# Feed-forward tile groups of 4, 10, 8 in place of 6, 8, 8, with the first down weights in two loads

### What is the reference?

```
D_MODEL = 1024; D_FF = 2816
def swiglu(h, w_in, w_out):
    gu = h @ w_in
    g, u = jnp.split(gu, 2, axis=-1)
    return (jax.nn.silu(g) * u) @ w_out

x = x + 0.5 * rmsnorm(swiglu(rmsnorm(x, f1_pre), f1_in, f1_out), f1_post)
... # projections, gated linear attention, stick-breaking attention, merge
x = x + 0.5 * rmsnorm(swiglu(rmsnorm(x, f2_pre), f2_in, f2_out), f2_post)
```

### What was edited?

The groups become 4, 10 and 8 tiles. The down product of the first group takes its weights in two loads of four D_MODEL tiles each, and its first two tiles are interleaved: both run over h tiles 0 to 2 before either reads h tile 3. In plain_end VectorE finishes the last plain tile's h before the block low parts, and block low part 2 moves behind it; ScalarE loses the split of the next weights at the start of plain_end, which is made one step earlier. What ScalarE does at the start of up1 (mix_front) moves to the fourth down tile. Buffers are enlarged or shared to make room (hold_h, kl_new on glr_all), a wait for k_stored goes ahead of one weight split far from here, and the DMA scratch of the program is set to 8192.

```diff
-GROUPS = (6, 8, 8)
-G_FIRST = (0, 6, 14)
+GROUPS = (4, 10, 8)
+G_FIRST = (0, 4, 14)
 PLAIN = GROUPS[0]
+FIRST_LOADS = 2
+PER_LOAD = KD // FIRST_LOADS
...
         @block.tensor
+            def first_down(name, ready):
+                down0 = f"{name}_down0"
+                def part(c, first, end):
+                    t, quad, use = ticket(Step(c), down0)
+                    pair, at_ = slot_pair(W0[down0] + c // PER_LOAD), c % PER_LOAD * PLAIN * P
+                    if first == 0:
+                        weights(W0[down0] + c // PER_LOAD)
+                        open_ticket(t, quad, use)
+                    for k in range(first, end):
+                        ready(k)
+                        cols = slice(at_ + k * P, at_ + (k + 1) * P)
+                        for n, (wt, act) in enumerate(((pair[0], h_hi), (pair[0], h_lo), (pair[1], h_hi))):
+                            for half in range(2):
+                                last = mm(PS[:, 4 * quad + half, 0:HALF], wt[:, cols], act[:, k, half * HALF:(half + 1) * HALF],
+                                          start=(k == 0 and n == 0), stop=(k == PLAIN - 1 and n == 2))
+                    if end == PLAIN:
+                        last.then_inc(sig["psum_full"], 1)
+                for c in range(2):
+                    part(c, 0, PLAIN - 1)
+                for c in range(2):
+                    part(c, PLAIN - 1, PLAIN)
+                for c in range(2, KD):
+                    part(c, 0, PLAIN)
...
             def ffn(name, b, first):
-                product(f"{name}_down0", KD, 1, PLAIN, H, h_tiles(first))
+                first_down(name, h_tiles(first))
...
         @block.scalar
             def plain_end(name):
                 f, up0, down0, st = int(name == "f2"), f"{name}_up0", f"{name}_down0", Step(PLAIN - 1)
-                split(st, up0, ticket(st, up0)[0])
                 for n in range(3, 6):
                     act.wait_ge(sig["a_gone"], 3 * f + n - 2)
                     block_high(f, n)
                 split(Step(0), down0, ticket(Step(0), down0)[0])
                 up_gate(up0, st)
                 up_high(up0, st)
                 block_high(f, 6)
                 act.wait_ge(sig["t_lo"], 7 * f + 4)
                 down_first(Step(0), *ticket(Step(0), down0))
...
             def ffn(name, b, after):
-                stage(f"{name}_down0", KD, down_first, first=1, follow=f"{name}_up1")
+                down0, up1 = f"{name}_down0", f"{name}_up1"
+                for c in range(1, KD):
+                    st = Step(c)
+                    if c == KD - 1:
+                        mix_begin(up1, Step(0))
+                    down_first(st, *ticket(st, down0))
+                    if c == PER_LOAD - 1:
+                        mix_front(up1, Step(0))
...
             block_high(0, 2)
-            up("f1_up0")(Step(3), *ticket(Step(3), "f1_up0"))
-            stage("f1_up0", PLAIN, up("f1_up0"), first=4, end=PLAIN - 1)
             plain_end("f1")
...
         @block.vector
             def plain_end(name, j):
                 f, up0, st = int(name == "f2"), f"{name}_up0", Step(PLAIN - 1)
                 t, quad, use = ticket(st, up0)
-                split(st, up0)
-                block_low(f, 3)
-                block_low(f, 4)
                 out_of(up0, j, st, t, quad, use)
                 product_of(up0, st, quad, use)
+                up_low(up0, st)
+                block_low(f, 2)
+                block_low(f, 3)
                 split(Step(0), f"{name}_down0")
-                up_low(up0, st)
-                block_low(f, 5)
-                block_low(f, 6)
+                for n in range(4, 7):
+                    block_low(f, n)
...
             def ffn(name, b, after):
-                stage(f"{name}_down0", KD, lambda st, t, quad, use: None, first=1, follow=f"{name}_up1")
+                full(dve, T0[f"{name}_down0"] + PER_LOAD - 1)
+                mix_front(f"{name}_up1", Step(0))
+                mix_low(f"{name}_up1", Step(0), 0)
...
             split(Step(3), "f1_up0")
             block_sum(0, 1)
-            up("f1_up0", 0)(Step(3), *ticket(Step(3), "f1_up0"))
-            stage("f1_up0", PLAIN, up("f1_up0", 0), first=4, end=PLAIN - 1)
-            block_low(0, 2)
             plain_end("f1", 0)
...
-            split_edge("f2_up0", 4)
+            split(Step(3), "f2_up0")
```

More of the change, by code:

```diff
@@ L98, in plan @@
         for n, g in enumerate(GROUPS):
-            parts += [(f"{name}_up{n}", g, g), (f"{name}_down{n}", KD, KD)]
+            parts += [(f"{name}_up{n}", g, g), (f"{name}_down{n}", KD if n else FIRST_LOADS, KD)]
         if name == "f1":
@@ L122, in build @@
     for name in ("f1", "f2"):
-        for g in GROUPS:
-            widths += [SLOT] * g + [g * P] * KD
+        for n, g in enumerate(GROUPS):
+            widths += [SLOT] * g + ([g * P] * KD if n else [PER_LOAD * g * P] * FIRST_LOADS)
         if name == "f1":
@@ L166, in build @@
         table = sb("table", [1, DEC_BATCH * N_PAGES], I32)
-        kl_new = sb("kl_new", [N_SAMPLE, P])
         decay_last = sb("decay_last", [P, 2, N_CH + DEC_BATCH])
@@ L174, in build @@
         work = sb("work", [P, 2, T])
-        glr = sb("glr", [GLA_RANK, 2, HALF])
+        glr_all = sb("glr_all", [P, 2, HALF])
+        glr = glr_all[0:GLA_RANK]
         with nc.sbuf_tensor("p_hi", [P, 2, T], F32R) as p_hi, nc.sbuf_tensor("p_lo", [P, 2, T], F32R) as p_lo:
@@ L200, in build @@
             pass
-        hold_h = sb("hold_h", [P, 24 * T])
+        hold_h = sb("hold_h", [P, 28 * T])
         def scratch(owner, at_, shape):
@@ L213, in scratch @@
             return v
+        kl_new = scratch(glr_all[:].rearrange("p a t -> p (a t)"), 0, [N_SAMPLE, P])
         work_flat = work[:].rearrange("p a t -> p (a t)")
@@ L370, in build @@
             for n in range(4):
-                PLACED[W0[name] + 4 + n] = tuple(t_[:, G_MAX * P * n:G_MAX * P * (n + 1)] for t_ in a_flat)
+                PLACED[W0[name] + 4 + n] = tuple(t_[:, GROUPS[ENDS] * P * n:GROUPS[ENDS] * P * (n + 1)] for t_ in a_flat)
         tail_flat = b_tail[:].rearrange("p a b k t -> p (a b k t)")
@@ L460, in down, with first_down @@
                 return parts
+            def first_down(name):
+                g = GROUPS[0]
+                for i in range(FIRST_LOADS):
+                    w = W0[f"{name}_down0"] + i
+                    slot, n = w % 2, PER_LOAD // 2
+                    load(w, slot, [(raw[:, slot, c * n * g * P:(c + 1) * n * g * P].rearrange("p (a n) -> p a n", a=n),
+                                    a[f"{name}_out"][PER_LOAD * i + c * n:PER_LOAD * i + (c + 1) * n, :, 0:g * P].rearrange(
+                                        "a p n -> p a n")) for c in range(2)])
             def packed(src, at_):
@@ L528, in _ @@
                         stage(f"{name}_up{n}", g, up(name, g0))
-                    stage(f"{name}_down{n}", KD, down(name, g0, g))
+                    if n:
+                        stage(f"{name}_down{n}", KD, down(name, g0, g))
+                    else:
+                        first_down(name)
                 if name == "f1":
@@ L1614, in keys_out @@
                 fn(kl_nat, PS[:, 7, :].rearrange("p (c n) -> p c n", c=N_CH), ACT.Copy)
-                fn(kl_new[:], PS[0:N_SAMPLE, 6, 64:64 + P], ACT.Copy).then_inc(sig["klt_out"], 1)
+                fn(kl_new, PS[0:N_SAMPLE, 6, 64:64 + P], ACT.Copy).then_inc(sig["klt_out"], 1)
             act.wait_ge(sig["small_in"], 32)
@@ L1788, in _ @@
             split_edge("out", 1, T0["merge"])
+            act.wait_ge(sig["k_stored"], 16)
             split_edge("out", 2, T0["merge"])
@@ L1813, in _ @@
             up("f2_up0")(Step(1), *ticket(Step(1), "f2_up0"))
-            split_edge("f2_up0", 4, T0["f2_up0"] + 2)
+            split(Step(3), "f2_up0", ticket(Step(3), "f2_up0")[0])
             block_high(1, 1)
@@ L1817, in _ @@
             block_high(1, 2)
-            up("f2_up0")(Step(3), *ticket(Step(3), "f2_up0"))
-            stage("f2_up0", PLAIN, up("f2_up0"), first=4, end=PLAIN - 1)
             plain_end("f2")
@@ L2250, in _ @@
             full(dve, t)
-            v.tensor_tensor(glr[:], PS[0:GLA_RANK, 4 * quad:4 * quad + 2, 0:HALF], rstd[0:GLA_RANK, 0],
+            v.tensor_tensor(glr, PS[0:GLA_RANK, 4 * quad:4 * quad + 2, 0:HALF], rstd[0:GLA_RANK, 0],
                             ALU.mult).then_inc(psum_free[quad], 1)
@@ L2357, in new_keys @@
                     dve.wait_ge(sig["sn_full"], 2 * p)
-                v.tensor_tensor(kl_batch, kl_new[:].unsqueeze(1).broadcast_to([N_SAMPLE, DEC_BATCH, P]),
+                v.tensor_tensor(kl_batch, kl_new.unsqueeze(1).broadcast_to([N_SAMPLE, DEC_BATCH, P]),
                                 batch_mask[0:N_SAMPLE, :].unsqueeze(2).broadcast_to([N_SAMPLE, DEC_BATCH, P]),
@@ L2628, in _ @@
             block_sum(1, 1)
-            up("f2_up0", 4)(Step(3), *ticket(Step(3), "f2_up0"))
-            stage("f2_up0", PLAIN, up("f2_up0", 4), first=4, end=PLAIN - 1)
```

(3 more changed lines are left out.)

### What did one profiled run look like?

The page is one execution under the profiler, slowest core; times in us unless marked ns, Lnnn a source line. Parts: engine busy times, 40 slices in busy tenths (PEclk is TensorE's granted clock), DMA queues, the critical chain, the costliest instruction groups (busy, mean ns, idle before and its releaser), DMA issues.

```text
span 1173.4 us, 23111 instructions
## 1 busy us (share of the span) xinstructions
PE 1154.8 (98%) x9266; PEld 1118.0 (95%) x9266; DVE 774.8 (66%) x1064; ACT 547.9 (47%) x759; POOL 105.8 (9%) x138
## 2 busy tenths in 40 slices
PE   7999999999999999999999999999999999999997
PEld 7999999999999999999877699999999999999996
DVE  6853887368845866655279738863887458864666
ACT  5433555235543632312378745533555235544555
POOL 1600000000002012112050020000000000003002
PEclk9999999999999999999999999999999999999999
DMA  6213331232224032123056151113421233215202
GB/s 221 87 29 130 116 108 54 90 123 93 89 72 143 23 107 74 60 69 114 2 176 240 37 180 36 51 47 106 142 96 51 87 126 107 89 54 180 73 1 77
DMA packets 45405, 110.29 MB, mean 94 GB/s; under 512 B 5458, under 2 KB 11618, under 8 KB 45202
## 3 DMA queue, kind: packets, MB, share of 16 engines
q1 hardware_dynamic: 43522, 103.13, 26.2%
q0 software_dynamic: 1232, 5.01, 1.3%
q10 hardware_dynamic: 576, 1.08, 0.3%
HBM read 103.57 MB, written 5.64 MB: 93 GB/s over the span
## 4 chain that ended last, share of the span: by engine, by line
PE 91%; DVE 5%; ACT 2%; DMA 1%; issue 1%; SPq 0%; DVEq 0%; ACTq 0%
PE PS L584 42%; PE PS L796 29%; PE PS L597 12%; PE PS L916 1%; PE PS L766 1%; DMA raw<-in_f_in 1%; PE PS L620 1%; PE PS L979 0%; PE PS L982 0%; DVE w_extra L2452 0%; PE PS L1023 0%; DVE extra L2439 0%; SPq L517 0%; PE PS L945 0%; DVE w_lo L1883 0%
## 5 line engine op out<-in xcount | busy, mean ns | idle before, releaser
L1306 ACT ACTIVATE w_hi<-raw 128x1024 fp32r<-128x1024 f32 (+2 forms) x77 | 93.2, 1211 | 151.8 <-PE PS L584 127.5
L1883 DVE TENSOR_TENSOR w_lo<-raw,w_hi 128x1024 fp32r<-128x1024 f32 (+2 forms) x76 | 107.8, 1418 | 78.6 <-ACT w_hi L1306 78.3
L796 PE MATMUL PS<-a_lo,w_hi 128*128 128x272 f32 x512 | 148.7, 290 | 0.0
L796 PE MATMUL PS<-a_hi,w_lo 128*128 128x272 f32 x512 | 147.6, 288 | 0.0
L796 PE MATMUL PS<-a_hi,w_hi 128*128 128x272 f32 x512 | 147.4, 288 | 0.0
L584 PE MATMUL PS<-a_hi,w_hi 128*128 128x272 f32 x656 | 139.4, 294 | 8.0 <-DVE w_lo L2184 7.6
L584 PE MATMUL PS<-a_lo,w_hi 128*128 128x272 f32 x656 | 136.3, 289 | 0.0
L584 PE MATMUL PS<-a_hi,w_lo 128*128 128x272 f32 x656 | 136.0, 289 | 0.0
L584 PE MATMUL PS<-h_hi,w_hi 128*128 128x272 f32 x576 | 119.6, 289 | 0.2
L584 PE MATMUL PS<-h_lo,w_hi 128*128 128x272 f32 x576 | 118.9, 288 | 0.0
L584 PE MATMUL PS<-h_hi,w_lo 128*128 128x272 f32 x576 | 118.7, 287 | 0.0
(11 more groups left out here) (473 smaller groups left out, 2608.2 us busy)
## 6 DMA issues: line engine op xcount, KB each, us to landing
raw<-in_f_in SPq DMA_DIRECT2D x86, 512.0 KB, 4.0
raw<-in_f_out SPq DMA_DIRECT2D x64, 256.0 KB, 2.8
raw<-in_w_rest SPq DMA_DIRECT2D x40, 256.0 KB, 2.8
raw<-in_f_out SPq DMA_DIRECT2D x32, 192.0 KB, 2.4
raw<-in_w_out SPq DMA_DIRECT2D x8, 512.0 KB, 4.5
raw<-in_ple_w_gate SPq DMA_DIRECT2D x8, 512.0 KB, 4.1
x<-in_x SPq DMA_DIRECT2D x8, 272.0 KB, 7.1
raw<-in_w_in SPq DMA_DIRECT2D x4, 512.0 KB, 4.1
```

The lines of the kernel that those rows point to most:

```text
L796: last = mm(PS[:, 4 * quad + bank, 0:HALF], w_[:, k * P:(k + 1) * P], a_[:, k, :], start=(start and k == 0 and i == 0), stop=(stop and k = ...
L1306: fn(pair[0][:, 0:width], raw[:, slot, 0:width], ACT.Copy).then_inc(sig["split_hi"], 1)
L1883: v.tensor_tensor(pair[1][:, 0:width], raw[:, slot, 0:width], pair[0][:, 0:width].bitcast(F32), ALU.subtract).then_inc(sig["split_lo"], 1)
```

### What were the times without the change?

| what | us |
| --- | --- |
| median of 3 runs | 1176.62 (1176.44 to 1177.34) |
| the profiled execution's own time | 1175.67 |
| its span in the profile | 1173.4 |
| PE (TensorE) busy | 1154.8 (98%), 9266 matmuls |
| DVE (VectorE) busy | 774.8 (66%) |
| ACT (ScalarE) busy | 547.9 (47%) |
| chain that ended last | PE 91%, DVE 5%, ACT 2% |

### What was predicted before the run?

TensorE was taken to bound both feed-forwards, fewer matmuls helping only if the hand-over stays covered. Stalls of 6.9 + 2.3 + 3.2 us less a 6.4 us gain gave +6.0 us: 1182.5 us expected, between 1178.5 and 1186.

### What happened to the run time?

New time over old: 1.0058, so slower.

The changed kernel takes 1182.68 us (median of 6 runs, 1182.12 to 1185.84) against 1176.59 us before (6 runs): ratio 1.0058, 95% interval 1.0048 to 1.0068, so 6.1 us slower. The profiled execution took 1184.16 us, with a span of 1182.0 us. The page of the changed kernel: busy time of TensorE, its granted clock in 40 slices, and the shares of the chain that ended last.

What follows compares the result with a forecast made beforehand.

Steps and rivals of the forecast that it cites:

- a gain of 6.4 us in all: Both feed-forwards: four tiles turned from plain to mixed save 5.8 us, and the short h_lo waits, about 0.3 us each, go.
- its sum up to the end of h_lo: Second feed-forward: from 768.59 us, four copies (1.02 each), split (1.8), silu about 774.5, h_lo at 777.5; stall 6.9 us.
- A second stall: First down tile's eviction, both feed-forwards: waits for low parts behind up_low (2.5 us), TensorE covers 1.5 us; 1.6 us, twice.
- stalls of 12.4: Both hand-overs: late h_lo costs 6.9 us (second feed-forward) and 2.3 (first), the eviction stalls 3.2.
- the sum of +6.0 us: Whole kernel: 6.9 + 2.3 + 3.2 us of stalls less the 6.4 us gain; slower, chance 0.78.
- The way to the other side: Hand-over: block sums end early, ScalarE's copies finish before the tile ends, only the gain remains, about 1170.3 us; faster, chance 0.12.

### Why the prediction held

The change made the kernel 6.1 us slower (1182.68 against 1176.59 us, ratio 1.0058) because the two plain tiles of each feed-forward that it turned into mixed ones had been the cover for work of ScalarE that its program puts ahead of the last plain tile's silu: copies of block operands, which only the mixed tiles read, and the split of a later weight tile. Without that cover TensorE got the last plain tile's h_lo 2.3 and 6.9 us late in the two hand-overs (a hand-over runs from the end of the last plain tile to the first mixed tile: 192 matmuls, 24.1 us at full rate), against a gain of 6.4 us in all. With the same instructions on every engine in the order in which TensorE needs them the kernel took 1174.08 us, less than the kernel before. Taken point by point:

- *Four tiles of 10.6 instead of 12.05 us give 5.8 us, and the short waits before the last h_lo 0.6 more.* Right: ten mixed tiles took 105.93 us, 10.59 each, and before, the 288 matmuls of the first down product took 36.52 and 36.55 us with such a wait, where 288 without one took 36.16.
- *ScalarE reaches the last plain tile's silu only after four block copies and a split, so h_lo comes late by 2.3 us in the first feed-forward and 6.9 in the second.* Right in mechanism and size. With 36 matmuls (4.51 us) of cover from the tile's end, TensorE wanted h_lo at 63.87 and 773.48 us and went on at 66.17 and 780.42: 2.30 and 6.94 us late. In the second, 1.58 us of the 6.94 went into an earlier wait, for the bank of the interleaved tile, which VectorE, late from its block sums, had not emptied; the forecast did not name this wait, but its sum up to the end of h_lo contained it. ScalarE's order accounts for 5.2 of the 6.94 us, from silu's operand at 772.24 us to silu's start at 777.46; the rest is VectorE's lateness. When ScalarE and VectorE got the same instructions in the order in which TensorE needs them, and nothing else changed, the kernel took 1174.08 us, 0.9981 (0.9972 to 0.9991) of the kernel before.
- *A second stall of 1.6 us in each feed-forward: the first down tile's eviction waits for two low parts of block operands on VectorE, and TensorE needs the bank after 12 matmuls.* The third down tile began 1.61 us later than 12 matmuls at full clock would have let it (69.28 after 66.17, 783.53 after 780.42) in both. But the term is not worth its size by itself: TensorE ran these matmuls at a granted clock of 0.66 in the first feed-forward, where it then stood 0.67 us, and of 0.51 in the second, where it never stood waiting there. With the low parts moved into VectorE's idle time, which takes this wait away, the kernel took 1182.37 us, 0.3 us less.
- *What the sum left out: the clock.* The granted clock was 0.89 and 0.95 in the two hand-overs of the profiled execution, where the kernel before had 1.00. The 144 matmuls of the last six down tiles took 20.33 us in the first, against 18.28 at full clock. The two hand-overs of that execution took 30.24 and 32.97 us, 15.0 more than twice 24.1, where the prediction had stalls of 12.4; the 2.6 us between lie in these 144 matmuls (20.33 and 18.41 us, where 144 at 12.05 us for 96 are 18.1). Less the gain of 6.4 that makes 8.6 us, and the profiled executions, 1184.16 and 1175.67 us, are 8.5 apart. So it is in part luck that the sum of +6.0 us met the 6.1 us between the medians: the profiled execution of the changed kernel lies 1.5 us above its median, that of the kernel before 0.9 below. How much the clock took in the median run stays open: only one execution was traced, and the mean clocks of the six runs, 0.994 to 0.998, do not order their times (1182.49 us at 0.998, but 1182.70 at 0.995).
- *The way to the other side: block sums that end early enough for the copies to be done when the tile ends.* It did not come: the sums ended at 771.6 us, 2.6 us behind the tile's end, in the second feed-forward; in the first they ended at 57.3, 2.0 us ahead of it, and the copies and the split still kept ScalarE until 63.2.

What the prediction left unsaid, and the experiments brought out, is that the delay does not belong to silu. With silu put ahead of the copies and the split, the wait for h_lo fell from 7.1 to 0.2 us and the kernel still took 1183.41 us, for the eviction of the first down tile, also ScalarE's, then stood behind the same copies, and TensorE waited 3.4 and 3.8 us for a bank. With the split alone moved behind silu it took 1180.6 us.

The Trainium skill, on the page "TensorE: Matmul & The Clock Gate", section "Architectural detail: the array is 16× 32×32, not 1× 128×128", says that ScalarE's and VectorE's queues are strictly first in, first out. The trace agrees: silu's operand was ready at 772.2 us and the activation ran at 777.46, after five others.

### What carries over to other kernels?

Before work is taken out of the engine that bounds a stage, list what the other engines do under its cover, and in what order: here 24 us of plain tiles hid 5 us of ScalarE work that nobody needed yet, and with them gone the program order turned it into a stall longer than the gain. An in-order engine that serves the bound one owes it several things in turn (here h_hi, then a free bank, then the next weights); moving one of them to the front only moves the wait, and the whole hand-over has to be put in the order of need. A wait of some microseconds on TensorE may cost more than its length, and a repair that shortens it may give less or more, because of what the clock does afterwards (here the same 144 matmuls took 20.33 us behind the waits and 18.28 at full clock).

### What did the runs show of the hardware?

The granted clock fell to its lower level (1.2 GHz, matmul pairs 0.45 us apart instead of 0.25) behind the waits of the hand-over: after waits of 1.6 and 5.0 us in the second feed-forward, after one of 2.1 us in the first, after 3.4 and 3.8 us with silu put first, and after 1.6 and 3.2 us with the split moved, in the second. The lower level lasted in the changed kernel from 67.0 to about 73.5 us and from 780.4 to about 784, and the clock rose again while matmuls ran one behind another. It stayed full behind waits of 0.3 and 1.3 us (the split moved, first feed-forward) and behind 1.6 and 1.2 us (the order of need). It did not fall alike in all executions of one kernel: the changed one had mean clocks from 0.994 to 0.998 and times from 1182.12 to 1185.84 us, where the kernel in the order of need stayed within 1.1 us over ten runs. The Trainium skill, on the page "TensorE: Matmul & The Clock Gate", section "What's actually happening", describes these two levels and that it is activity that releases the lower one; the rows agree, with 0.227 us per matmul of 272 columns at the lower level and the rise amid matmuls.
